# Placing the weight ring and the feed-forward buffers at the activations' offset modulo 512 bytes

**Profiler page.** How to read it: one execution, slowest core, us unless ns; L and a number is a source line. 1 busy time by engine, 2 the same in 40 slices (tenths; PEclk the granted TensorE clock), 3 DMA queues, 4 the chain that set the end, 5 groups by cost and what they waited for, 6 DMA issues and landing times.

```text
span 1700.0 us, 24659 instructions
## 1 busy us (share of the span) xinstructions
PE 1630.0 (96%) x8997; PEld 1370.6 (81%) x8997; DVE 1127.3 (66%) x1801; ACT 943.6 (56%) x1529; POOL 117.7 (7%) x172
## 2 busy tenths in 40 slices
PE   7998999989899998999999789999999998899999
PEld 7886888888678887888888578888888887578887
DVE  5956755677675667766667467666766665667665
ACT  5555655557665556555566565555655565665554
POOL 0701000000000000000003310000000001510000
PEclk9999999999999998999999899999999999899999
DMA  9332464673344644656564026645565674026652
GB/s 340 104 124 100 149 211 159 209 254 131 105 163 161 220 148 149 198 172 206 180 243 149 1 91 207 205 165 188 184 198 172 214 236 174 1 89 209 204 166 99
DMA packets 216786, 283.91 MB, mean 167 GB/s; under 512 B 8328, under 2 KB 152712, under 8 KB 216712
## 3 DMA queue, kind: packets, MB, share of 16 engines
q1 hardware_dynamic: 216330, 282.72, 49.7%
q10 hardware_dynamic: 382, 0.20, 0.0%
HBM read 281.81 MB, written 1.09 MB: 166 GB/s over the span
## 4 chain that ended last, share of the span: by engine, by line
PE 54%; DVE 4%; ACT 2%; POOL 1%; issue 0%; ACTq 0%; DVEq 0%
PE banks L989 19%; PE banks L990 10%; PE banks L761 7%; PE banks L762 7%; PE banks L763 7%; PE banks L1312 1%; PE banks L1325 1%; PE banks L1345 1%; DVE ring_lo L350 1%; PE banks L2941 0%; DVE layer L1377 0%; DVE ffn_down_lo L1110 0%; POOL normed L2488 0%; PE banks L689 0%; DVE residual L588 0%
## 5 line engine op out<-in xcount | busy, mean ns | idle before, releaser
L989 PE MATMUL banks<-act_both,ring_hi 128*128 128x512 f32 x2112 | 751.7, 397 | 3.9 <-DVE act_both L628 2.0
L990 PE MATMUL banks<-act_both,ring_lo 128*128 128x256 f32 x2112 | 592.3, 280 | 0.0
L989 PEld LDWEIGHTS banks<-act_both,ring_hi 128*128 128x128 f32 x2112 | 397.2, 188 | 101.8 <-issue 4.1
L990 PEld LDWEIGHTS banks<-act_both,ring_lo 128*128 128x128 f32 x2112 | 397.3, 188 | 5.0
L1105 DVE TENSOR_TENSOR ring_lo<-weight_slots,ring_hi 128x1024 fp32r<-128x1024 f32 x240 | 283.3, 1222 | 61.6 <-ACT ring_hi L1060 61.3
L1060 ACT ACTIVATE ring_hi<-weight_slots 128x1024 fp32r<-128x1024 f32 x240 | 239.2, 1044 | 0.4 <-DMA weight_slots<-in_ffn_w 0.4
L1074 ACT ACTIVATE normed<-banks 128x512 f32<-128x512 f32 x132 | 79.0, 598 | 289.0 <-PE banks L990 289.0
L350 DVE TENSOR_TENSOR ring_lo<-weight_slots,ring_hi 128x1024 fp32r<-128x1024 f32 (+4 forms) x150 | 182.1, 1226 | 76.3 <-ACT ring_hi L342 73.8
L761 PE MATMUL banks<-ffn_down_hi,ffn_hidden_hi 128*128 128x512 f32 x528 | 207.5, 393 | 0.5 <-DVE ffn_down_lo L1110 0.2
L762 PE MATMUL banks<-ffn_down_lo,ffn_hidden_hi 128*128 128x512 f32 x528 | 206.8, 392 | 0.0
L763 PE MATMUL banks<-ffn_down_hi,ffn_hidden_lo 128*128 128x512 f32 x528 | 205.9, 390 | 0.0
(11 more groups left out here) (380 smaller groups left out, 1910.2 us busy)
## 6 DMA issues: line engine op xcount, KB each, us to landing
weight_slots<-in_ffn_w SPq DMA_DIRECT2D x44, 1024.0 KB, 6.8
weight_slots<-in_ffn_w_gate SPq DMA_DIRECT2D x44, 1024.0 KB, 5.4
weight_slots<-in_ffn_w_up SPq DMA_DIRECT2D x44, 1024.0 KB, 8.0
weight_slots<-in_ffn_w_down SPq DMA_DIRECT2D x88, 512.0 KB, 8.5
weight_slots<-in_ffn_w SPq DMA_DIRECT2D x44, 512.0 KB, 8.4
weight_slots<-in_ev_w_in SPq DMA_DIRECT2D x6, 2048.0 KB, 13.7
weight_slots<-in_od_w_in SPq DMA_DIRECT2D x5, 2048.0 KB, 11.7
weight_slots<-in_ab_w_in SPq DMA_DIRECT2D x4, 2048.0 KB, 11.2
```

The costliest lines, as they stand in the source:

```text
L989: pe.matmul(bank, k.hi(n)[:, q, :], k.act_both[:, q], start=q == 0, stop=False, skip_group_check=True)
L990: return pe.matmul(bank[:, 0:S], k.lo(n)[:, q, :], k.act_hi[:, q, :], start=False, stop=q == KD - 1, skip_group_check=True)
```

**Timings so far.**

| | us |
|---|---|
| median of 3 runs | 1700.38 (1699.99 to 1702.6) |
| profiled execution, own time | 1701.9 |
| its span | 1700.0 |
| TensorE matmuls busy | 1630.0 (96%) |
| TensorE weight loads busy | 1370.6 (81%) |
| VectorE busy | 1127.3 (66%) |
| ScalarE busy | 943.6 (56%) |
| granted TensorE clock, mean | 0.987 |

**Task.**

```python
D_MODEL, SEQ, D_FF = 1024, 256, 2816          # four layers in all, two of each block

def swiglu(x, w13, w2):
    a, b = jnp.split(x @ w13, 2, axis=-1)
    return (jax.nn.silu(a) * b) @ w2

def first_block(...):
    for layer in range(DEPTH):
        if layer % 2 == 0:
            proj = x @ ev_w_in[e]
            ...
            mix = jnp.concatenate([ya, yb], axis=-1) @ ev_w_out[e]
        else:
            proj = x @ od_w_in[o]
            ...
            mix = jnp.concatenate([yc, yd], axis=-1) @ od_w_out[o]
        x = layer_norm(ALPHA * x + mix, ln_g[layer, 0], ln_b[layer, 0])
        x = layer_norm(ALPHA * x + swiglu(x, ffn_w13[layer], ffn_w2[layer]), ln_g[layer, 1], ln_b[layer, 1])
    return x

def swiglu_half(x, g, w_gate, w_up, w_down):
    h = rms_norm(x, g)
    return (jax.nn.silu(h @ w_gate) * (h @ w_up)) @ w_down
```

**Change tried.** The two kept pairs of ring buffers become one tensor, and so do the two staged pairs of each stage. In it the first high part starts 64 bytes (LEAD, 16 floats) below the offset of `act_both` modulo 512, and each high part's room is 64 bytes longer than its data. Parts of the projections are written 64 bytes into that room, and so at the offset of `act_both`; high parts of the feed-forwards are written at its start, 64 bytes below that offset. All low parts lie at the offset of `act_both`. The length of the tensor is such that what is allocated behind it, the buffers of a feed-forward among it, starts at the offset of `act_both` too. Before, no buffer's offset was chosen: the kept ring lies 50496 bytes behind the start of `act_both` (its own 16384, `layer`'s 34048, `sink`'s 64). No instruction is added or taken away.

```diff
--- before.py
+++ after.py
@@ -32,6 +32,10 @@
 BANK = 512
 RING = 4
 PART = 2 * BANK
+ROW = 512
+LEAD = 16
+FFN_LEAD = 0
+STRIDE = 2 * PART + ROW // 4
 LAYER = TT * 2720 + 12 * S
 KEPT = 2
 
@@ -87,6 +91,7 @@
     closes: bool
     slot: int
     last_in_slot: int
+    shift: int
 
 
 class Steps:
@@ -125,13 +130,14 @@
         self.xn = sb("normed", [P, TT, D], F32)
 
 
+        self.act_at = nc.sbuf_base
         self.act_both = sb("act_both", [P, KD, 2, S], F32R)
         self.act_hi, self.act_lo = self.act_both[:, :, 0, :], self.act_both[:, :, 1, :]
         self.layer = sb("layer", [P, LAYER], F32)
         self.sink = sb("sink", [P, 2, 8], F32)
         self.n_rings = 0
-        self.ring_hi, self.ring_lo = ([sb(f"ring_{n}{i}", [P, PART], F32R) if i < KEPT else None for i in range(RING)]
-                                      for n in ("hi", "lo"))
+        self.ring_hi, self.ring_lo = [], []
+        self.add_ring(KEPT, lambda shape: sb("ring_kept", shape, F32R))
         self.spare = sb("gains_and_squares", [P, 3, D], F32)
         self.gb, self.scratch = self.spare[:, 0:2, :], self.spare[:, 2, :]
         self.r_rows = sb("rrms_rows", [P, S], F32)
@@ -221,6 +227,16 @@
 
 
 
+    def add_ring(self, n, make):
+
+        base = -(-self.nc.sbuf_base // 32) * 32
+        lead = (self.act_at - 4 * LEAD - base) % ROW // 4
+        ring = make([P, lead + STRIDE * n + LEAD - ROW // 4])
+        for i in range(n):
+            at = lead + STRIDE * i
+            self.ring_hi.append(ring[:, at:at + LEAD + PART])
+            self.ring_lo.append(ring[:, at + LEAD + PART:at + LEAD + 2 * PART])
+
     def slot_view(self, j, k, n, at=0):
         return self.slot[:, j % SLOTS, at:at + k * n].rearrange("p (k n) -> p k n", k=k)
 
@@ -233,11 +249,11 @@
             before = self.arrived[j - SLOTS] if j >= SLOTS else 0
             self.arrived.append(before + (16 * len(pieces) if j else 0))
 
-        def add_part(item, raw, opens, closes, slot=None):
+        def add_part(item, raw, opens, closes, slot=None, shift=LEAD):
             n = len(self.parts)
             slot = (self.parts[-1].slot + 1 if n else 0) % RING if slot is None else slot
             earlier = [m for m in range(n) if self.parts[m].slot == slot]
-            self.parts.append(Part(raw, item, opens, closes, slot, earlier[-1] if earlier else -1))
+            self.parts.append(Part(raw, item, opens, closes, slot, earlier[-1] if earlier else -1, shift))
 
         def columns(name, mat, k, width, order=None, cuts=None, between=None):
 
@@ -273,7 +289,7 @@
                 for f in range(2):
                     for u in range(2):
                         raw = self.slot_view(len(self.items), KD, S, 2048 * u)[:, :, P * f:P * f + P]
-                        add_part(len(self.items), raw, f == u == 0, False)
+                        add_part(len(self.items), raw, f == u == 0, False, shift=FFN_LEAD)
                 h = slice(256 * c, 256 * c + 256)
                 add((gate[:, h].rearrange("(k p) n -> p k n", p=P), KD, 256, 0),
                     (up[:, h].rearrange("(k p) n -> p k n", p=P), KD, 256, 2048))
@@ -307,9 +323,8 @@
     def open_ring(self, stage):
 
         self.n_rings += 1
-        for i in range(KEPT, RING):
-            for ring, n in ((self.ring_hi, "hi"), (self.ring_lo, "lo")):
-                ring[i] = stage.enter_context(self.nc.sbuf_tensor(f"ring{self.n_rings}_{n}{i}", [P, PART], F32R))
+        self.add_ring(RING - KEPT, lambda shape: stage.enter_context(
+            self.nc.sbuf_tensor(f"ring{self.n_rings}", shape, F32R)))
 
     def layer_views(self, *shapes):
 
@@ -322,7 +337,8 @@
     def hi(self, n):
 
         _, k, w = self.parts[n].raw.shape
-        return self.ring_hi[self.parts[n].slot][:, 0:k * w].rearrange("p (k n) -> p k n", k=k)
+        at = self.parts[n].shift
+        return self.ring_hi[self.parts[n].slot][:, at:at + k * w].rearrange("p (k n) -> p k n", k=k)
 
     def lo(self, n):
```

**Predicted.** The prediction took TensorE's matmul pace to bound the kernel. Gate and up 2.6, down 3.3 and projections 5.9 us made 11.8 us; two thirds, 8 us, were counted, giving 1692 us, range 1668 to 1704.

**Effect.** New time over old: 0.9877, so faster.

The change makes the kernel 1.2% faster: 1681.11 us, the median of four runs (1676.32 to 1684.78), against 1701.43 us for four runs of the kernel before. The ratio is 0.9877, with a 95% interval from 0.9860 to 0.9894. The prediction said 1692 us, 8 us less; it was 20 us less.

A forecast was written before the change was run, and what follows sets the result against it.

The forecast's parts named there:

- The term that was mis-sized: Gate and up in the feed-forwards: 66 slow steps going at the fast half's pace, 66 x 0.04 = 2.6 us saved.
- The terms that came to nothing: Down products at the fast pace, 66 x 0.05 = 3.3 us saved; projections, half of 74 groups of 24 matmuls, 5.9 us.
- sum of 11.8: Gate and up, down and projections together, in us, if every slow stretch went at the fast pace; two thirds counted.
- The danger named: Shared offset makes weight loads and moving reads collide; fast half falls to slow pace or beyond, about 1710 us; slower 0.13.

**Why the prediction was right about the side and wrong about the size.**

**What limits.** The prediction said that TensorE bounds the kernel, that nothing waits ahead of gate and up, and that only the pace from matmul to matmul can move the end. That held: no instruction was added or removed, TensorE's busy time fell by 25.1 us (1630.0 to 1604.9), the span by 25.4 us, and the busy times of VectorE and ScalarE stayed within 1.1 us.

**The term that was mis-sized.** The prediction took the faster of the two halves of the ring as the best pace there is: 32 gate and up matmuls in 5.61 us against 5.65 in the slow half, so 66 steps x 0.04 = 2.6 us. Both halves were slow. After the change, which puts the high weight parts of gate and up 64 bytes below the activations' offset and the low parts at it, either half takes 5.45 us, which is 66 x 0.20 + 66 x 0.16 = 23.8 us; summed over the trace, gate and up fell from 747.0 to 723.1 us, by 23.9. That is the whole gain. Its own figure for 12 down matmuls, 2.56 us against 2.72 at one column per cycle of 2.4 GHz, gave a hint that a faster pace could exist, and was used for the range but not for the sum. The same figure for the stretch is 16 x 768 columns / 2.4 GHz = 5.12 us, against 5.61.

**The terms that came to nothing.** Down was to give 3.3 us and the projections 5.9. They went from 375.2 to 376.0 us and from 354.6 to 354.6. So of the 8 us forecast, two thirds of a sum of 11.8, some 6 were expected where nothing came, and the 24 us came where some 2 were expected; that the direction was right rests on the slack the prediction had seen in gate and up, and partly on luck. In the down product both operands moved together, as the prediction noted; the stretch that took 2.77 us now takes 2.75, its neighbour 2.75 in place of 2.72. The 5.9 us also took three groups of 256-column matmuls for all 1776, of which 888 have 512 columns. In the projections the 512-column matmuls gained (232 to 227 ns by the median) and the 256-column ones lost (117 to 120 ns, waits left out), so that three groups of 24 of the latter, at 2.88, 2.81 and 2.72 us before, all take 2.88 us.

**The danger named was real.** The prediction feared that a shared offset lets weight loads and streaming reads collide. With the high weight parts of the feed-forwards put exactly at the activations' offset, and all else as changed, both stretches take 5.64 us and the kernel 1702.9 us, 1.0011 of the kernel before: the whole gain is gone. The 64 bytes of the change keep it out of that place. The prediction did not weigh this part of the change by itself. That reads collide there is its explanation; the runs show the pace, not the reason.

**The main cause, as shown.** The pace of gate and up depends on where the high and the low weight parts lie against the activations, both at once. Moving the high parts alone by 64 bytes takes a stretch of 32 matmuls from 5.45 to 5.64 us, moving the low parts alone takes it to 5.58. In the table 448 bytes past an offset are 64 below the next one:

| high, low part past the activations' offset (bytes, modulo 512) | 32 matmuls, us | kernel, us |
|---|---|---|
| 448 and 0 (the change) | 5.45 | 1681.11 |
| 192 and 256 (ring moved by 256) | 5.45 | 1680.05 |
| 0 and 64 (ring moved by 64) | 5.55 | 1692.33 |
| 448 and 448 (low parts moved) | 5.58 | 1694.16 |
| 64 and 128 (ring moved by 128) | 5.60, 5.61 | 1699.73 |
| 0 and 0 (high parts moved) | 5.64 | 1702.9 |
| 320 and 384 kept, 224 and 288 staged (before, with a gap of 64) | 5.64, 5.58 | 1702.47 |
| 320 and 320 kept, 160 and 160 staged (before) | 5.65, 5.61 | 1701.43 |

With activations, ring and buffers all moved by 160 bytes the kernel took 1681.18 us, so it is distances that count, not addresses. The pace is the same whether ScalarE and VectorE are both idle or both busy beside it (235 ns behind a matmul of 512 columns before, 227 after, in either case), so they are not the cause. With the feed-forwards' own buffers alone back at 160 bytes past the activations' offset it took 1684.41 us, its ratio's interval overlapping with that of the change, so the ring has nearly all of the gain.

**What stays open.** That the weight load of the next matmul and the streaming read of the running one meet in memory is a guess that fits the direction of these numbers, but it was not isolated: no run separated the two reads, and it does not say why the matmuls beside the unmoved low parts slowed too (227 to 236 ns). The period of 256 bytes rests on one move of the ring; 320 and 384 with 5.64 us against 64 and 128 with 5.60 us, in kernels of different layout, shows that it is not the whole description. Why a place that slows one kind of matmul speeds another was not settled either.

The Trainium skill, in "SBUF — State Buffer", section "Who interferes with whom", gives TensorE two independent read ports, one for the streaming operand and one for the weight load, and says that TensorE never waits on anyone. The traces agree as far as transfers and the other engines go: the 5.45 us were the same with a DMA share of 1.09 and of 0.00, and the 227 ns the same with ScalarE and VectorE idle and busy. From independent ports alone one would not expect that the same matmuls take 5.64 us when the high weight parts have moved by 64 bytes. That was measured; whether a port waited is not shown.

**What to carry to other kernels.**

Where TensorE streams without waits, compare the distance between the starts of matmuls with columns over clock (here the slowest placement was 10% above it and the best 6%). The relative offsets of weights and streaming operand are worth a sweep, of high and low parts separately, for each product by itself. Here the projections were left at a slow place: at 120 ns in place of 113 for 792 matmuls of 256 columns that is some 5 us, an estimate; no run combined the best place of both products. The faster of two variants seen in a profile is not the floor, and a term of a forecast should not stop there. One offset for everything is no rule: here it was among the worst places for gate and up.

**What the runs showed of the hardware that was not expected.**

- Moving one stationary operand by 64 bytes changed the pace of a stream of float32r matmuls by 3.5% (5.45 against 5.64 us for 32), at a granted clock of 1.00, while a weight load took 188 to 189 ns on average in both. It shows as distance between starts and in the mean duration of the matmuls (391 to 400 ns for 512 columns, 276 to 281 for 256).
- The best place differs by product. Weight parts at the activations' offset gave 2.88 us for 24 projection matmuls of 256 columns, and 64 bytes past it 2.72 us; the latter is 6% less, and nothing but placement differs. In the kernel before, three such groups took 2.88, 2.81 and 2.72 us.
- The best pace seen in a stretch of full 128x128 matmuls, 227 ns for 512 columns and 113 for 256, is 6% above columns over 2.4 GHz (213 and 107 ns) in both sizes. The Trainium skill, in "TensorE: Matmul & The Clock Gate", section "Wait — 56ns, not 53.3ns?", has a fixed 2.5 ns per matmul at the full clock; for these sizes that makes an estimate of 216 and 109 ns. No such stretch here reached that, and the excess here, 14 and 6 ns, is in proportion to the columns.
